# Layer 1's modulation leaves the attention of a one-core diffusion block: from GpSimd there to VectorE and TensorE in the first expert stage

### What does this kernel compute?

```python
def modulation(cvec, w, b):
    m = jax.nn.silu(cvec) @ w + b          # w: 1024 x 6144 for each layer
    return jnp.split(m, 6, axis=-1)

for l in range(DEPTH):                     # DEPTH = 2
    sp1, cp1, gp1, sp2, cp2, gp2 = modulation(c_ctx, w_mod[l], b_mod[l])
    ss1, cs1, gs1, ss2, cs2, gs2 = modulation(c[:, None, :], w_mod[l], b_mod[l])
    hp = adaln(xp, norm1_g[l], sp1, cp1)
    hs = adaln(xs, norm1_g[l], ss1, cs1)
    if l % 2 == 0:
        qp, kp, vp = project_qkv(hp, attn_wqkv[a])      # attention, 8 heads
        ...
    else:
        ...                                             # pooling mixer
    # then norm2, 16 experts (gate, up, down), gated residual
```

### What was edited?

Layer 1's modulation is taken out of the attention: `wmB`, its loads, GpSimd's whole block and the 12 products in `sums` go. In the attention's place the experts of layer 0 make it, one sixteenth (384 columns) in each expert: SyncE loads `wm` (1.57 MB) behind the gate and up slots, VectorE adds up two chunks behind each of the four pieces (`modulate(e, c)`), and TensorE does 6 small products (`mod_sums`) behind the third down group.

The split of the next head's weights moves too: ScalarE makes `whh` piece i at n = 2 + i of the score half, VectorE makes `whl` piece i at n = 4 + i. SyncE's waits for `w_lo` stay as they were. The head loop on ScalarE and VectorE is written as seven turns and a last one without the split.

```diff
@@ attention: SyncE and GpSimd
-                        load_wmB(h)
                         store_kv(h)
                         sp.wait_ge(S["rot_T"], NR * h + 1)
                         load_kc(h + 1)
                         for i in (2, 3):
                             sp.wait_ge(S["w_lo"], 4 * h + 3 + i)
                             load_w(h + 1, i)
...
-                @block.gpsimd
-                def _(pool):
-                    def split(i, raw_in, step):
...
-                    def modulate(h):
...
@@ attention: TensorE
-                    def sums(h, first, stop):
...
-                            pe.wait_ge(S["wmB_used"], DC * h + DC + 2)
...
                             if n == TT:
-                                sums(h, 0, 8)
-                            if n == TT + 1:
-                                sums(h, 8, SUMS)
+                                sums(h)
@@ attention: ScalarE
+                    def split_high(h, i):
+
+                        if i == 0:
+                            act.wait_ge(S["qkv_mm"], TT * h + TT)
+                        act.wait_ge(w_in[i % 2], 64 * h + 96 + 32 * (i // 2))
+                        nc.scalar.activation(whh[:, 2 * i:2 * i + 2], wraw[:, i % 2], ACT.Copy).then_inc(S["w_hi"], 1)
...
                             if 2 <= n <= TT:
                                 aT_out(h, n - 2, 1)
                                 aT_out(h, n - 2, 2)
+                            if more and n in (2, 3, 4, 5):
+                                split_high(h, n - 2)
@@ attention: VectorE
+                    def split_low(h, i):
+
+                        dve.wait_ge(S["w_hi"], 4 * h + 5 + i)
+                        nc.vector.tensor_tensor(whl[:, 2 * i:2 * i + 2], wraw[:, i % 2], whh[:, 2 * i:2 * i + 2].bitcast(F32),
+                                                ALU.subtract).then_inc(S["w_lo"], 1)
...
+                            if more and n in (4, 5, 6, 7):
+                                split_low(h, n - 4)
@@ experts: SyncE
+                        if mods:
+                            sp.wait_ge(S["wm_used"], DC * e)
+                            sp.dma_start(wm[:], wmod[:, :, bass.ds(e * MB, MB)]).then_inc(S["wm_in"], 16)
                         sp.wait_ge(S["y_mm"], 3 * e + 1)
@@ experts: TensorE
+                    def mod_sums(e):
+
+                        pe.wait_ge(S["wm_used"], DC * e + DC)
+                        for i in range(2 * MB // P):
+                            j, cond = i // 2, i % 2
+                            last = nc.tensor.matmul(bank[:, GB[0], i:i + 1], macc[:, cond, j * P:(j + 1) * P], ones[:, 0:1],
+                                                    start=True, stop=True)
+                        last.then_inc(S["modcol_mm"], 1)
...
+                            if mods and m == 2:
+                                mod_sums(e)
@@ experts: VectorE
+                    def modulate(e, c):
+
+                        if c == 0:
+                            dve.wait_ge(S["wm_in"], 16 * e + 16)
+                            dve.wait_ge(S["modc_done"], e + 1)
+                        else:
+                            dve.wait_ge(S["wm_used"], DC * e + c)
+                        for cond in range(2):
+                            dst, k = macc[:, cond], silu[:, cond, c:c + 1]
+                            last = (nc.vector.scalar_tensor_tensor(dst, wm[:, c], k, dst, ALU.mult, ALU.add) if c
+                                    else nc.vector.tensor_scalar(dst, wm[:, c], k, None, ALU.mult))
+                        last.then_inc(S["wm_used"], 1)
...
+                            if mods:
+                                modulate(e, 2 * j)
+                                modulate(e, 2 * j + 1)
                         adaln(e + 1)
```

More of the change, by code:

```diff
@@ L693, in times_v, with sums @@
                             last.then_inc(S["pv_mm"], 1)
-                    SUMS = 2 * (MA + MB) // P
-                    def sums(h, first, stop):
-                        if first == 0:
-                            pe.wait_ge(S["wmA_used"], DC * h + DC)
-                            pe.wait_ge(S["wmB_used"], DC * h + DC + 2)
-                        for i in range(first, stop):
+                    def sums(h):
+                        pe.wait_ge(S["wmA_used"], DC * h + DC)
+                        for i in range(2 * MA // P):
                             j, cond = i // 2, i % 2
@@ L811, in _, with head @@
                     act.sem_inc(S["o_evac"], 1)
-                    with act.Fori(0, H) as h:
+                    def split_high(h, i):
[3 more added lines that the diff above has]
+                        nc.scalar.activation(whh[:, 2 * i:2 * i + 2], wraw[:, i % 2], ACT.Copy).then_inc(S["w_hi"], 1)
+                    def head(h, more):
                         high(h, 0)
@@ L846, in _ @@
                                                      ).then_inc(S["o_evac"], 1)
+                    with act.Fori(0, H - 1) as h:
+                        head(h, True)
+                    head(H - 1, False)
                 @block.vector
@@ L915, in _, with head @@
                     dve.wait_ge(S["tab_in"], 32)
-                    with dve.Fori(0, H) as h:
+                    def split_low(h, i):
+                        dve.wait_ge(S["w_hi"], 4 * h + 5 + i)
+                        nc.vector.tensor_tensor(whl[:, 2 * i:2 * i + 2], wraw[:, i % 2], whh[:, 2 * i:2 * i + 2].bitcast(F32),
+                                                ALU.subtract).then_inc(S["w_lo"], 1)
+                    def head(h, more):
                         for t in range(LT):
@@ L932, in _ @@
                                 rotate(h, LAST)
[L933 to L938, removed]
+                            if more and n in (4, 5, 6, 7):
+                                split_low(h, n - 4)
+                        dve.wait_ge(S["modcol_mm"], h + 1)
+                        first, n = 2 * DC + MA // P * h, MA // P
+                        nc.vector.tensor_tensor(modc[:, bass.ds(first, n), :],
+                                                bank[:, 1, 0:2 * n].rearrange("p (n s) -> p n s", s=2),
+                                                bmod2[:, bass.ds(first, n), :], ALU.add).then_inc(S["modc_done"], 1)
+                    with dve.Fori(0, H - 1) as h:
+                        head(h, True)
+                    head(H - 1, False)
         def mixer_and_route(layer, pT, off):
@@ L1369, in experts @@
                 si, off = sb(f"ex_si{layer}", [P, 2], off, U32)
+                mods = layer == 0
+                MB = SECT * P // E
+                if mods:
+                    wm, off = sb("ex_wm", [P, DC, MB], off)
+                    macc, off = sb("ex_macc", [P, 2, MB], off)
+                    wmod = a["w_mod"][1].rearrange("(c p) n -> p c n", p=P)
                 assert off <= nc.sbuf_usable_end, off
@@ L1386, in _ @@
                         sp.dma_start(dst, src).then_inc(ring_in[i], 16)
+                        if mods and i == 7:
+                            sp.dma_start(wm[:], wmod[:, :, 0:MB]).then_inc(S["wm_in"], 16)
                     with sp.Fori(1, E) as e:
```

31 lines of the change are left out of this document (16 added, 15 removed).

### What does the profiler show before the change?

How to read it: one execution, slowest core, us unless ns; L and a number is a source line. 1 busy time by engine, 2 the same in 40 slices (tenths; PEclk the granted TensorE clock), 3 DMA queues, 4 the chain that set the end, 5 groups by cost and what they waited for, 6 DMA issues and landing times. The chain is left out here.

```text
span 3838.2 us, 61763 instructions
## 1 busy us (share of the span) xinstructions
PE 3328.2 (87%) x24360; PEld 3170.1 (83%) x24360; DVE 1857.8 (48%) x2724; ACT 760.3 (20%) x1770; POOL 863.6 (22%) x722
## 2 busy tenths in 40 slices
PE   5778877887779499999999999634999999999995
PEld 2778777886767399999999999523999999999995
DVE  4877687768756633232332323478332332323323
ACT  3334442443342000101001010211001001010011
POOL 2764466436501000000100001151000101001011
PEclk8899989988989699999999999766999999999997
DMA  5222112211123388786887867125886887868873
GB/s 190 58 69 64 53 54 73 65 49 54 57 97 130 135 306 280 244 295 234 296 280 244 293 234 265 56 77 182 276 294 233 296 272 253 293 234 295 273 252 123
DMA packets 409424, 722.27 MB, mean 188 GB/s; under 512 B 16737, under 2 KB 320514, under 8 KB 409378
## 3 DMA queue, kind: packets, MB, share of 16 engines
q1 hardware_dynamic: 388770, 669.12, 50.3%
q0 software_dynamic: 11616, 38.94, 4.0%
q10 hardware_dynamic: 8992, 13.63, 1.2%
HBM read 673.40 MB, written 48.23 MB: 188 GB/s over the span
## 5 line engine op out<-in xcount | busy, mean ns | idle before, releaser
L1470 PE MATMUL bank<-ex_xT,ring 128*128 128x144 f32 x11264 | 1389.1, 286 | 5.6 <-issue 2.8
L1470 PEld LDWEIGHTS bank<-ex_xT,ring 128*128 128x128 f32 x11264 | 1385.4, 190 | 6.4 <-issue 5.8
L1487 PE MATMUL bank<-ex_hid,ring 128*128 128x144 f32 x5632 | 698.5, 287 | 0.0
L1487 PEld LDWEIGHTS bank<-ex_hid,ring 128*128 128x128 f32 x5632 | 691.6, 190 | 0.9
L1426 POOL DMA_INDIRECT xres_lat<-ex_ye,ex_si x32 | 52.0, 1625 | 1747.8 <-ACT ex_ye L1524 1747.8
L1571 DVE TENSOR_SCALAR ex_yeC<-bank,valC 16x512 f32<-16x512 f32 x64 | 44.7, 734 | 668.2 <-PE bank L1500 668.2
L1559 DVE TENSOR_SCALAR ex_t<-ex_ge 128x432 f32<-128x432 f32 (+1 forms) x128 | 46.9, 366 | 662.3 <-ACT ex_ge L1510 662.3
L1560 DVE RECIPROCAL ex_t<-ex_t 128x432 f32<-128x432 f32 (+1 forms) x128 | 336.4, 2628 | 4.5
L1510 ACT ACTIVATE ex_ge<-bank 128x432 f32<-128x432 f32 (+1 forms) x128 | 64.0, 500 | 1305.6 <-PE bank L1470 1305.6
L1518 ACT ACTIVATE ex_yT<-bank,modc 128x128 f32<-128x128 f32 x256 | 95.3, 372 | 767.6 <-PE bank L1487 767.6
L894 DVE TENSOR_REDUCE nm<-bank 128x1 f32<-128x1152 f32 x144 | 176.6, 1234 | 119.4 <-PE bank L661 119.4
(11 more groups left out here) (224 smaller groups left out, 3995.1 us busy)
## 6 DMA issues: line engine op xcount, KB each, us to landing
ring<-in_expert_w_gate SPq DMA_DIRECT2D x96, 1536.0 KB, 8.6
ring<-in_expert_w_up SPq DMA_DIRECT2D x96, 1536.0 KB, 12.3
ring<-in_expert_w_down SPq DMA_DIRECT2D x96, 1536.0 KB, 12.1
ring<-in_expert_w_gate SPq DMA_DIRECT2D x32, 1024.0 KB
ring<-in_expert_w_up SPq DMA_DIRECT2D x32, 1024.0 KB, 8.6
ring<-in_expert_w_down SPq DMA_DIRECT2D x32, 1024.0 KB, 18.4
wmB<-in_w_mod SPq DMA_DIRECT2D x64, 384.0 KB, 3.3
wraw<-in_attn_wqkv SPq DMA_DIRECT2D x64, 192.0 KB, 2.9
```

Of the source, the lines that this page charges most:

```text
L1470: last = nc.tensor.matmul(bank[:, banks[j % 2], f * CAP:(f + 1) * CAP], wv[:, c, f * P:(f + 1) * P], xT[:, c], start=(c == 0), stop=(c == ...
L1487: last = nc.tensor.matmul(bank[:, YB[m // 3], (m % 3) * CAP:(m % 3 + 1) * CAP], wv[:, q, m * P:(m + 1) * P], hid[:, f], start=(f == 0), st ...
```

### How long did it take before?

| | |
|---|---|
| median of 3 runs | 3849.5 us (3841.78 to 3851.74) |
| span of the profiled execution, first to last instruction | 3838.2 us |
| attention, first projection product to last `modc` write | 82 to 1101 us |
| experts of layer 0, experts of layer 1 | about 1335 to 2440, about 2690 to 3796 us |
| PE, PEld, DVE, ACT, POOL busy | 87%, 83%, 48%, 20%, 22% of the span |
| POOL busy in a head's projection half, in an expert stage | 55 of 72 us, 5.5 of 100 us |

### What happened to the run time?

The edit saved 3.2% of the run time.

The changed kernel takes 3725.0 us (median of 4 runs, 3721.6 to 3726.0), beside it the kernel before 3850.6 (4 runs, 3841.8 to 3854.1): a ratio of 0.968, 95% interval 0.966 to 0.969. The prediction was 3733, range 3690 to 3775, and faster with a chance of 0.93. The profiled execution took 3726.0 us with a span of 3724.2.

A forecast was written before the change was run, and what follows sets the result against it. VectorE, slowed by GpSimd, was taken to bound the projections and TensorE the experts. Terms -174 - 35 - 16 + 2 + 71 + 14 + 22 = -116 us, set against the 3849.5 median, gave 3733, range 3690 to 3775.

The forecast's parts named there:

- projection halves: Attention heads' projections without GpSimd's work: tiles fall from 7.69 to 4.84 us, 22 a head, -174 us (-160 to -184).
- split off GpSimd: Score halves of the seven heads that split: 4.95 us less each with GpSimd gone, -35 us.
- sums: Twelve products fewer in each head's sums: 2.0 us a head, -16 us.
- split fits: Split on ScalarE and VectorE fits their idle time in the score half; 0.3 us a head for what doesn't, +2.
- stalls for the load: Score half: high parts 2 and 3 wait on ScalarE for wraw reloads, 5.4 and 4.8 us late, +71 us.
- clock behind them: TensorE's clock falls after the score half's waits for reloads: 2 us a head, +14 us (0 to +40).
- products in the experts: Layer 0's experts: six more TensorE products each, 1.37 us an expert, +22 us (0 to 44).
- The tail: Projection half, last latent rotate to the context's, 15.94 us: at least 4.7 less, 6 taken, at most 7.2.
- One slow stretch a head: Score half: one stretch of lowered TensorE clock expected per head, after two idle times of about 5 us.
- Rival 2: Score half: the waits for reloads don't come about, or only one; 3648 without both, near 3690 with one; chance 0.10.
- Rival 3: Score half: TensorE's clock falls at each wait for a reload, costing 4 us each, +42, 3775; chance 0.08.
- rival 4: Layer 0's experts: VectorE gets late with its additions, 2.5 us an expert, +40, 3773; chance 0.05.

The follow-up runs named there:

- pieces split later: First experiment: changed kernel with high parts 2 and 3 made two n later and low parts 2 and 3 one n later; 3635.1 us, 0.945 of the kernel before.
- third experiment: Kernel before without GpSimd's products and additions for layer 1's modulation; wmB loads, sums and GpSimd's split stay; 3669.8 us, ratio 0.954.
- second timing of the changed kernel: Changed kernel, unaltered, timed again over four executions beside one with two extra memsets; 3717.7 us (3716.0 to 3726.3).
- fourth: Changed kernel without the six mod_sums products of each expert and VectorE's wait for them; loads and additions stay; 3698.1 us, 0.961 of the kernel before.
- Four buffers: Changed kernel with four wraw buffers instead of two, all four pieces loaded at the head's start; 3637.9 us, 0.945 of the kernel before.

### Why was the prediction right?

The time fell inside the range and the mechanism is as it was told. The terms against what the traces and experiments give (halves of a head cut as in the windows above and added over eight heads; before: 560.5 and 458.8 us):

| step | predicted | measured | from |
|---|---|---|---|
| projection halves | -174 | -182.9 | 560.5 to 377.6 |
| score halves: split off GpSimd -35, sums -16, split fits +2 | -49 | -48.5 | 458.8 to 410.3, pieces split later |
| stalls for the load +71, clock behind them +14 | +85 | +83.8 | 494.1 less 410.3 |
| products in the experts | +22 | +21.3 | 1105.5 to 1126.8 |
| sum | -116 | -126.3 | medians: -125.6 |

- **The projection half** was the one term that was clearly mis-sized, by 8.9 us, about as much as the whole error of 8. Over the eight heads the stretch from the first to the last latent `rotate` falls from 391.9 to 267.1 us, by 124.8, where 15.7 a head or 125.6 were counted. The tail up to the context's `rotate` falls from 125.5 to 70.4, by 55.1 or 6.9 a head, near the upper bound of 7.2, where 6 was taken. And 2.9 ahead of the first `rotate` had not been counted at all. So what was off is mainly the choice of 6 in the tail: TensorE is busy 45.91 of the 46.74 us of the whole half, so it sets the pace of the tail as well.
- **GpSimd's doing.** Shown by the experiment that took out its arithmetic alone. `low` is 0.42 instead of the up to 1.69 that were allowed for, so the little that was to spare is ample.
- **The score half.** Head 7, which has no split, takes 51.3 as predicted, 1.9 less by the twelve products. No run takes only the split off GpSimd, but in the score half the third experiment and the first differ just by the split and the twelve products. From the one to the other head 7 loses 1.9 us and the heads with a split 6.5 on the mean, so GpSimd's split cost 4.6 a head, 32 in all (35 predicted). That the row of the table comes out within 0.5 is partly luck: its terms were off by up to 3, and the errors nearly cancel.
- **The splits** were given 2 us for what doesn't fit, and it is nothing: exp to exp is 5.77 with a piece in it, 5.78 without one.
- **The stalls.** Predicted 5.4 and 4.8, measured 5.4 and 5.0; the clock 2 a head predicted, 1.9 seen: 1.4 in the next n and 0.47 within the second stall. One slow stretch a head was expected, and there were two. Rival 2 did not come about by itself, but both experiments that brought it about on purpose gave 3635 and 3638, where its price of 85 would lead to 3640 from the measured 3725. Rival 3's half clock came behind both stalls, as the earlier trace rows suggested, so its sign appeared, but at 12.0 a head for stalls and clock together it can't have cost 8 of its own.
- **The experts.** All of the cost is the products. An addition takes 0.61 us and not 0.53, and was hidden all the same, so rival 4 had its margin. The DMA engines are busy 0.81 of the stage, where 0.82 was expected.
- **The span and the median.** The sum was set against the median without saying where the 11.3 us between span and median lie. Every later profile shows 1.8 us outside the span; so the first trace belongs to an execution of about 3840, and its mixer was one of the short ones. Setting the sum against the median was right, but how close it came is in part the luck of the executions: the second timing of the changed kernel has a median of 3717.7, 15 below the forecast. A difference of the two first spans alone (-114.0) would have hidden 12 us: attention -147.6, experts +21.3, mixer +8.5, middle +3.0, ahead of the attention +1.0, the rest -0.2.

The page "Perfetto Trace Analysis" of the Trainium skill (section "Optimizing Scalar/DVE Operations") says that GpSimd and VectorE share an SBUF read port, so that moving work between the two might not help. The slowing agrees with a shared port (an addition takes 2.03 us beside GpSimd's arithmetic and 0.746 without it), though no run here shows that the port is its cause. That the move might not help is not borne out in this case: taking GpSimd's share of the work out gave 175 us in the projection halves (third experiment), and VectorE, doing it where it idles, cost 0.7 with the load (fourth).

A version that beats both kernels is the change with pieces 2 and 3 split later: 3635 us, 0.945 of the kernel before. Four buffers give the same within 0.1%.

### What carries over to other kernels?

When VectorE is slow in one stage only, compare the same instruction in a stretch where GpSimd rests: a forecast built on that gap came within 5% of the gain in the projections here. When a split or copy is moved into another engine's order, place it by when its buffer is freed plus the reload, not by when its turn seems free: two high parts that stood two n too early gave back 84 of 210 us. And take two traces of before, if the median of the runs lies far above the span, ahead of putting a stage's change down to the edit.

### What did the runs show of the hardware that was not expected?

- VectorE beside busy GpSimd: 2.03 us on the mean for an addition of 128 x 512 against 0.745, and the slow stretch slows small instructions too (`low` 1.57 against 0.42). Loads of the same size without GpSimd's arithmetic leave 0.746. Not all instructions are slowed: between the kernel before and the changed one the means over the attention go from 965 to 425 ns for `rot<-m,m`, 1566 to 418 for `low` and 2027 to 745 for the additions, which read two arrays of the SBUF, but stay at 415 and 424 for `m<-bank,ctab` and 1234 and 1235 for the row maxima, which read PSUM and at most one array of the SBUF.
- TensorE with the same instructions, busy 11.56 of 12 us, is granted 1.00 of its clock in one execution and 0.86 in another; over those two mixers it is 227 and 236 us.
- A buffer freed on VectorE is loaded anew and seen by ScalarE 3.75 to 4.38 us later (14 reloads of 128 x 768 in the changed kernel), with SyncE between them.
